# First attention: values kept in the array, weights scaled before the turns, gates turned

### What does this kernel compute?

```python
# first block: h = rms_norm(x) @ w_in gives q, k, v, branch gates, z and the MLP gates
p = softmax(q k^T * scale - slope * dist)      # masked; eight NSA heads (selected and
o = p @ v                                      # window branches), eight MoBA heads
oa = g_cmp * o_cmp + g_slc * o_slc + g_win * o_win
ya = oa * silu(za)                             # 256 tokens x 512
yb = ob * silu(zb)
m  = sigmoid(gA) * (ya @ w_branch_a) + sigmoid(gB) * (yb @ w_branch_b)
x  = x + post_norm(m @ w_o)
# a second block follows: context attention, latent attention, 16 experts
```

### Which lines change?

Each unit's weights are multiplied by the reciprocal sum (and the branch gate) after the exponentials and before they are turned: ScalarE scales one head's, VectorE the other's. The value products have the values as the stationary operand, one head in each half of the columns, so the output comes with features in the partitions and 256 tokens in the free dimension. The z tiles and the compressed branch are computed in the same layout, with the columns of W6 and the rows of WA put in the order of the head pairs. The four turns of y go away; ScalarE makes the high part of y and VectorE the low part from the full value. In products with two outputs the loop over quarters of the weights is now outside the loop over outputs.

```diff
@@ schedule
         if name in ROUND_AFTER:
             r = ROUND_AFTER[name]
+            if 0 <= r - 1 < len(UNITS):
+                out.append(("normalise", r - 1))
             if r < len(UNITS):
                 out.append(("score", r))
...
-        if name == "cO1":
+        if name == "gA10":
             out.append(("ya", 0))
+        if name == "gA01":
+            out.append(("ya low", 0))
         if name == "gA11":
             out.append(("yb", 0))
+            out.append(("yb low", 0))
@@ ScalarE
+                elif kind == "normalise":
+                    u = n
+                    eng.wait_ge(unit_recips, u + 1)
+                    for q in range(TOK):
+                        k = spn[:, u % 2, 0, P * q:P + S * q]
+                        ins = act.activation(k, k, ACT.Copy, scale=rc[:, u, q:q + 1])
+                    ins.then_inc(p_scaled_a, 1)
...
+                    copy(high, full, None, 0.5).then_inc(y_high, 1)
@@ parts_product
-                for i, o in enumerate(outs_):
-                    for c in range(chunks):
-                        if not last and i == 0 and c % 2 == 0:
-                            eng.wait_ge(split_v, 4 * k + quarter + c // 2 + 1)
-                        for n, (a, b) in enumerate(((0, 0), (0, 1), (1, 0))):
-                            ins = pe_.matmul(o, lhs(a, c, i), rhs(b, c, i), start=(c == 0 and n == 0),
-                                             stop=(c == chunks - 1 and n == 2))
-                        if last and i == len(outs_) - 1 and c % 2 == 1 and c < chunks - 1:
-                            ins.then_inc(part_used, 1)
+                for c in range(0, chunks, 2):
+                    if not last:
+                        eng.wait_ge(split_v, 4 * k + quarter + c // 2 + 1)
+                    for i, o in enumerate(outs_):
+                        for d in (c, c + 1):
+                            for n, (a, b) in enumerate(((0, 0), (0, 1), (1, 0))):
+                                ins = pe_.matmul(o, lhs(a, d, i), rhs(b, d, i), start=(d == 0 and n == 0 and i == 0),
+                                                 stop=(d == chunks - 1 and n == 2 and i == len(outs_) - 1))
+                    if last and c < chunks - 2:
+                        ins.then_inc(part_used, 1)
@@ TensorE
-                elif name[:3] in ("yaT", "ybT"):
-                    eng.wait_ge(ya_ready if name[1] == "a" else yb_ready, 1)
-                    turn_tiles(name, (oa if name[1] == "a" else ob)[:, int(name[3]), :])
...
                 elif kind == "turn":
                     u = n
-                    eng.wait_ge(exps, u + 1)
+                    eng.wait_ge(p_scaled_a, u + 1)
+                    eng.wait_ge(p_scaled_v, u + 1)
...
-                    for b in range(2):
-                        c = HD * b if typ != MOBA else HD * (2 * j + b)
-                        o = VB[:, 128 * b:128 * b + 128]
-                        pr = ptn[:, u % 2, b, :]
-                        pe_.matmul(o[:, 0:64], pr[:, 0:P], v[:, 0, c:c + HD], start=True, stop=True)
-                        pe_.matmul(o[:, 64:128], pr[:, P:2 * P], v[:, 0, c:c + HD], start=True, stop=False)
-                        ins = pe_.matmul(o[:, 64:128], pr[:, 2 * P:3 * P], v[:, 1, c:c + HD], start=False, stop=True)
+                    for t, a in ((0, 0), (1, P)):
+                        for b in range(2):
+                            c = HD * b if typ != MOBA else HD * (2 * j + b)
+                            ins = pe_.matmul(VB[HD * b:HD * b + HD, a:S], v[:, t, c:c + HD],
+                                             ptn[:, u % 2, b, S * t:S * t + S - a], start=(t == 0), stop=(t == 1),
+                                             tile_position=(0, HD * b))
@@ VectorE
+            def unit_normalise(u):
+                kind, j = UNITS[u]
+                eng.wait_ge(exps, u + 1)
...
+                eng.wait_ge(unit_recips, u + 1)
+                for q in range(TOK):
+                    k = spn[:, u % 2, 1, P * q:P + S * q]
+                    ins = dve.tensor_scalar(k, k, rc[:, u, 2 + q:3 + q], None, ALU.mult)
+                ins.then_inc(p_scaled_v, 1)
...
+                if kind == NSA:
+                    ins = dve.tensor_copy(oa[:, j, :], o)
+                elif kind == WIN:
+                    ins = dve.tensor_tensor(oa[:, j, :], oa[:, j, :], o, ALU.add)
+                else:
+                    ins = dve.tensor_tensor(ob[:, j, :], zb[:, j, :], o, ALU.mult)
```

More of the change, by code:

```diff
@@ L130 @@
 N_VEC = 16
-VEC_AFTER = {"wa10": [0], "ybT1": [1], "cxT11": [2, 3, 4, 5], "wb00": [6, 7], "mT00": [8, 9], "wo00": [10, 11, 12, 13], "cc0": [14, 15]}
+VEC_AFTER = {"wa00": [0], "wa10": [1], "cxT11": [2, 3, 4, 5], "wb00": [6, 7], "mT00": [8, 9], "wo00": [10, 11, 12, 13], "cc0": [14, 15]}
 VEC_LOADS = {"W9": [0, 1], "M7": [2, 3], "W11": [4, 5], "WO0": [6, 7, 8, 9], "C1": [10, 11], "WO1": [12, 13, 14, 15]}
@@ L334, in build @@
         eg = view(mo, 0, 2048, "p (t d) -> p t d", t=TOK)
-        oa = view(mo, 2048, 1024, "p (t d) -> p t d", t=TOK)
-        ob = view(mo, 3072, 1024, "p (t d) -> p t d", t=TOK)
+        oa = view(mo, 2048, 1024, "p (j s) -> p j s", j=4)
+        ob = view(mo, 3072, 1024, "p (j s) -> p j s", j=4)
         qaT = view(qk, 0, 1024, "p (j s) -> p j s", j=4)
@@ L340, in build @@
         kbT = view(qk, 3072, 1024, "p (j s) -> p j s", j=4)
-        za = view(zz, 0, 1024, "p (t d) -> p t d", t=TOK)
-        zb = view(zz, 1024, 1024, "p (t d) -> p t d", t=TOK)
+        za = view(zz, 0, 1024, "p (j s) -> p j s", j=4)
+        zb = view(zz, 1024, 1024, "p (j s) -> p j s", j=4)
         vSW = view(vv, 0, 512, "p (t i d) -> p t i d", t=TOK, i=2)
@@ L356, in build @@
         kcD = view(vc, 3520, 32, "p (g n) -> p g n", g=2)
-        vcD = view(vc, 3552, 512, "p (g d) -> p g d", g=2)
+        vcD = view(vc, 3552, 256)
         cB = view(vc, 4064, 256)
@@ L539, in build @@
         c_vec = sem("c_vec")
+        p_scaled_a = sem("p_scaled_a")
+        p_scaled_v = sem("p_scaled_v")
+        unit_recips = sem("unit_recips")
         ya_ready = sem("ya_ready")
-        yb_ready = sem("yb_ready")
+        y_high = sem("y_high")
+        y_low = sem("y_low")
         m_ready = sem("m_ready")
@@ L853, in own @@
                 eng.wait_ge(act_step, steps[0])
+            eng.dma_start(ident[:, :], A["ident"]).then_inc(early_in, 16)
             eng.dma_start(gcol, A["norm_pre"]).then_inc(gain_in, 16)
-            eng.dma_start(ident[:, :], A["ident"]).then_inc(early_in, 16)
             def copy(dst, src, name=None, scale=1.0):
@@ L932, in _ @@
                     copy(ptn[:, u % 2, 0, :], TB[0][:, 0:CAUSAL]).then_inc(turned_a, 1)
+                elif kind in ("ya", "yb"):
+                    if kind == "ya":
+                        eng.wait_ge(ya_ready, 1)
+                    else:
+                        eng.wait_ge(outs, len(UNITS))
+                    high, full = ((yaT, oa), (ybT, ob))[kind == "yb"]
+                    copy(high, full, None, 0.5).then_inc(y_high, 1)
                 elif kind == "dense":
@@ L967, in _ @@
                         dst = za if name[1] == "a" else zb
-                        act.activation(dst[:, int(name[2]), :], D_(name)[:, :], ACT.Tanh, scale=0.5)\
-                           .then_inc(tanhs, 1)
+                        i = int(name[2])
+                        act.activation(dst[:, 2 * i:2 * i + 2, :], D_(name)[:, :].rearrange("p (j s) -> p j s", j=2), ACT.Tanh,
+                                       scale=0.5).then_inc(tanhs, 1)
                     elif name[:2] in ("gA", "gB"):
@@ L1355, in dense @@
                     done(turned_products(name, "W1", 256 * i, i == 1), name)
-                elif name[:2] in ("va", "vb", "za", "zb", "gA", "gB"):
+                elif name[:2] in ("za", "zb"):
+                    i = int(name[2])
+                    begin(name)
+                    done(turned_products(name, {"za": "W6", "zb": "W7"}[name[:2]], 256 * i, i == 1), name)
+                elif name[:2] in ("va", "vb", "gA", "gB"):
                     t = int(name[2])
-                    sl = {"va": "W2", "vb": "W5", "za": "W6", "zb": "W7", "gA": "W8", "gB": "W10"}[name[:2]]
+                    sl = {"va": "W2", "vb": "W5", "gA": "W8", "gB": "W10"}[name[:2]]
                     if name[:2] in ("gA", "gB") and name[3] == "1":
@@ L1405, in dense @@
                     kept(eng, "cP")
-                    q = int(name[2])
                     begin(name)
-                    for g in range(2):
-                        ins = pe_.matmul(D_(name)[:, 256 * g:256 * g + 256], cPT[:, 2 * q + g, :], vcD[:, g, :],
+                    for k in range(2):
+                        ins = pe_.matmul(D_(name)[:, S * k:S * k + S], vcD[:, P * k:P * k + P], cPT[:, int(name[2])::2, :],
                                          start=True, stop=True)
                     done(ins, name)
-                elif name[:3] in ("yaT", "ybT"):
```

(58 more changed lines are left out.)

### What does the profiler show before the change?

One profiled execution on the slowest core, in us unless ns is written; L12 is line 12 of the kernel. 1 busy time (PEld: TensorE's weight loads), 2 busy tenths in 40 slices (PEclk: granted clock), 3 DMA queues, 4 the chain that ended last, 5 costly groups with the idle time before them and its releaser, 6 DMA issues.

```text
span 632.1 us, 8828 instructions
## 1 busy us (share of the span) xinstructions
PE 568.5 (90%) x3510; PEld 372.4 (59%) x3510; DVE 298.7 (47%) x701; ACT 213.9 (34%) x453; POOL 38.9 (6%) x68
## 2 busy tenths in 40 slices
PE   8999999999999999999998999999989765675685
PEld 7988977777867887868774444455443411321232
DVE  2556467675668977774747766234220100100002
ACT  3345443654523622665337754131110100100002
POOL 2000000000000000010004433000000000000000
PEclk9999999999999999999999999999999997897899
DMA  9984965659679887435658333768999999999994
GB/s 358 331 284 166 378 272 199 255 227 383 268 311 432 321 302 290 173 113 234 245 242 336 163 101 134 311 244 324 399 430 427 425 428 426 428 423 431 426 419 175
DMA packets 23069, 193.36 MB, mean 306 GB/s; under 512 B 4211, under 2 KB 5619, under 8 KB 11253
## 3 DMA queue, kind: packets, MB, share of 16 engines
q1 hardware_dynamic: 21732, 190.11, 75.4%
q0 software_dynamic: 288, 1.57, 0.6%
q10 hardware_dynamic: 1008, 1.12, 0.6%
HBM read 191.21 MB, written 1.06 MB: 304 GB/s over the span
## 4 chain that ended last, share of the span: by engine, by line
PE 65%; DMA 20%; DVE 6%; ACT 3%; SPq 2%; issue 1%; POOL 1%; ACTq 0%; POOLq 0%; DVEq 0%
PE bank L1240 27%; DMA ring<-in_stream 19%; PE bank L1904 6%; PE bank L1217 5%; PE bank L1228 5%; PE bank L1840 2%; PE bank L1286 2%; PE bank L1768 2%; PE bank L1703 2%; PE bank L1555 2%; PE bank L1826 2%; SPq L833 2%; PE bank L1616 1%; PE bank L1950 1%; PE bank L1662 1%
## 5 line engine op out<-in xcount | busy, mean ns | idle before, releaser
L1240 PE MATMUL bank<-weight_parts,u_parts 128*128 128x512 f32 (+1 forms) x384 | 116.5, 386 | 0.8 <-DVE weight_parts L2216 0.4
L1240 PEld LDWEIGHTS bank<-weight_parts,u_parts 128*128 128x128 f32 x384 | 69.9, 188 | 17.0 <-issue 2.7
L2216 DVE TENSOR_TENSOR weight_parts<-ring,weight_parts 128x1024 fp32r<-128x1024 f32 x56 | 66.5, 1222 | 23.9 <-ACT weight_parts L859 21.9
L859 ACT ACTIVATE weight_parts<-ring 128x1024 fp32r<-128x1024 f32 x56 | 57.2, 1055 | 14.5 <-PE bank L1240 14.1
L1240 PE MATMUL bank<-weight_parts,x_parts 128*128 128x512 f32 (+1 forms) x128 | 48.4, 378 | 0.0
L1240 PE MATMUL bank<-u_parts,weight_parts 128*128 128x256 f32 x192 | 36.5, 286 | 0.9 <-DVE weight_parts L2216 0.7
L1193 POOL TENSOR_TENSOR small<-small 128x1 f32<-128x1 f32 (+1 forms) x14 | 8.5, 608 | 417.8 <-DVE small L2649 200.0
L921 ACT ACTIVATE sp<-sp,small 128x128 f32<-128x128 f32 (+1 forms) x48 | 21.3, 444 | 32.0 <-DVE small L2125 32.0
L1240 PEld LDWEIGHTS bank<-u_parts,weight_parts 128*128 128x128 f32 x192 | 30.4, 191 | 2.4 <-issue 1.2
L1141 ACT ACTIVATE sp<-bank 128x512 f32<-128x512 f32 x4 | 2.4, 597 | 74.1 <-PE bank L1904 74.1
L2621 DVE SCALAR_TENSOR_TENSOR sp<-sp,bank 128x512 f32<-128x512 f32 x4 | 2.7, 685 | 52.2 <-ACT sp L1141 52.2
(11 more groups left out here) (367 smaller groups left out, 1064.1 us busy)
## 6 DMA issues: line engine op xcount, KB each, us to landing
ring<-in_stream SPq DMA_DIRECT2D x35, 2048.0 KB, 9.7
qk<-in_stream SPq DMA_DIRECT2D x9, 2048.0 KB, 12.5
parts<-in_stream SPq DMA_DIRECT2D x9, 2048.0 KB, 20.0
tabs<-in_stream SPq DMA_DIRECT2D x6, 2048.0 KB, 17.1
mo<-in_stream SPq DMA_DIRECT2D x5, 2048.0 KB, 26.9
vvc<-in_stream SPq DMA_DIRECT2D x5, 2048.0 KB, 30.0
ring<-in_stream SPq DMA_DIRECT2D x6, 1024.0 KB, 6.4
vvc<-in_vecs SPq DMA_DIRECT2D x12, 512.0 KB, 8.6
```

The source lines that it names most:

```text
L859: ins = act.activation(dst, src, ACT.Copy, scale=scale)
L1240: ins = pe_.matmul(o, lhs(a, c, i), rhs(b, c, i), start=(c == 0 and n == 0), stop=(c == chunks - 1 and n == 2))
L2216: dve.tensor_tensor(quarter(low, name, q), quarter(slot(name), name, q), quarter(high, name, q).bitcast(F32), ALU.subtract).then_inc(split ...
```

### What were the times without the change?

| | before |
|---|---|
| median of 3 runs | 634.29 us (631.79 to 634.8) |
| span of the profiled execution | 632.1 us |
| PE busy | 568.5 us (90%) |
| DVE busy | 298.7 us (47%) |
| ACT busy | 213.9 us (34%) |
| chain: PE, DMA, DVE, ACT | 65%, 20%, 6%, 3% |
| chain, products of parts (L1240) | 27% |
| HBM read | 191.21 MB |

### Did it help?

Slower: a run takes 3.1% more time than it did.

The changed kernel takes 653.43 us (median of 4, 650.7 to 656.83) against 634.54 us: 3.1% slower, ratio 1.0311 with a 95% interval of 1.027 to 1.0351.

What follows compares the result with a forecast made beforehand. TensorE was taken to set the pace in the first attention. Stalls of 19 us less 7.5 won gave +11; with 3 to 5 us hidden, the forecast was 641.0 us against 634.54 before, range 631.5 to 647.0.

Steps and rivals of the forecast that it cites:

- the stalls: First attention: turns wait for scaling reached only after the dense tile's eviction, sometimes also the last quarter's split; 19 us lost.
- The gain of 7.5 us: First attention: won by wider value products, no turning of y and fewer waits, less what turned gates give back; 7.5 us.
- The value products: First attention: six small products become four wide ones in column-half pairs, saving 0.4 to 0.5 us a round, 6 in twelve.
- The turned gates: First attention: a turned tile of 48 products takes 5.75 us instead of 5.56, giving back 0.8 us of the gain.
- Some of it will hide in waits for weights and in later stages: Beyond the first attention: waits for weights and later stages set partly by DMA absorb 3 to 5 us of the loss.
- The prediction's own first sentence: First attention: TensorE sets the pace with short waits, so time won or lost there reaches the end nearly whole.
- The strongest way that was named to the other side: First attention: only four boundary rounds stall, value products gain twice the allowance; 11 us loss against 14, ending at 631.5 us.

Runs made afterwards that it cites:

- late scaling in the old layout: Kernel before the change, plus only the weight scaling ahead of the turns, placed where the change has it; value products, outputs, gates and y turns as before: 670.45 us, ratio 1.0552.

### Why was the prediction right in its direction and too small?

The main cause: TensorE's turns of each unit's weights now wait for a scaling that stands late in the ordered work of ScalarE and VectorE. That is 20.2 us of waits, and with the same scaling moved ahead of the tile and its splits the kernel took 626.6 us instead of 653.4, which is 1.3% faster than before the change (0.9872, 0.9846 to 0.9897).

- **Slower, by the place of the scaling: right.** The prediction gave the stalls 19 us; the trace has 20.2. It put 2.6 to 3.3 us at four rounds in which the split of a slot's last quarter comes in between, 1.5 at two and 0.8 to 1.0 at five; the trace has 2.5 to 3.3 at four, 1.5 and 2.0 at two and 0.5 to 1.7 at five. With the scaling moved ahead in the six rounds at a slot's end alone, 5.1 us of waits were left and the kernel took 632.6 us. The Trainium skill says in "PSUM — Partial Sum Buffer", Engine vs sequencer instructions, that the queues of ScalarE and VectorE are strictly first in, first out; the trace agrees: VectorE took up the reciprocal at 153.0 us, directly behind the split that ended at 152.4 and the gates' product, though the exponentials it needs had been ready since 145.3.
- **The gain of 7.5 us: right.** With the waits gone the kernel was 7.2 us faster by the medians, 8 us by the ratio, and 7.3 us ahead in the trace at the end of the first attention (the same run of 48 products starts at 186.99 against 194.28 us). The value products took 0.80 us against 1.28 before, 5.8 us in twelve rounds where 6 had been allowed. The turned gates gave back 1.3 us and not 0.8: the four tiles took 5.74 to 5.95 us (with the scaling ahead) against 5.48 to 5.57. The Trainium skill says in "TensorEngine Tiling (Array Packing)", Key Properties, that different tiles of the array load and multiply in parallel; the trace agrees: in the changed kernel the two products of a pair start 0.01 us apart (118.80 and 118.81 us, then 119.07 and 119.08), and the four take 0.80 us, near the 0.85 of the four score products in two row halves. What the new order of quarters gives by itself was not tried.
- **"Some of it will hide in waits for weights and in later stages", 3 to 5 us: wrong.** This step failed first. After the first attention the changed kernel is 20.2 us behind, as the same run of 72 products of the next stage shows (kernel before, then after):

```profile
281.39 14.71 PE bank L1240 x72
```

```profile
301.56 14.73 PE bank L1262 x72
```

At the end it is 19.6 us behind, so 0.6 us was made up. The prediction's own first sentence, that time lost here reaches the end nearly whole, was the right one. The three long transfers on which the chain of the last stage rests took 37.1, 41.1 and 29.1 us, against 36.8, 41.3 and 29.8 before: they moved with the loss and took up next to none of it.
- **The lower clock: left out, 6 to 7 us.** This is the larger part of the miss. The prediction took every row at the speed it had before, and gave no reason. Filling the waits with turns that nobody reads, and leaving the waits themselves, brought the kernel from 653.4 to 647.5 us (7.0 us by the place of the same row in the two traces) and the granted clock from 60 to 195 us from 0.94 to 1.00. The slow rows of the changed kernel come to 7 to 8 us by my sum: turns of 1.54 us against 0.88, value products of 1.48 against 0.80, compressed outputs of 3.56 against 1.93, one tile of 6.57 against 5.76. The Trainium skill warns in "TensorE: Matmul & The Clock Gate", HAM oscillation — how this bites in real kernels, that gaps in TensorE's work cost the full clock, and counts half of the throttled time as the loss; the trace agrees, with value products of 1.48 us at a granted clock of 0.50 and of 0.80 at 1.00.

So the sum is: 20.2 us of waits and 6 to 7 of clock, less 7 to 8 gained, about +19, as measured. The forecast had 19 less 7.5 and took 4 off for what would hide. It came out 12.4 us low: 6 to 7 are the clock, 4 what was to hide, and 1 the waits.

The strongest way that was named to the other side, that only four rounds at a slot's end stall for 11 us and the value products gain twice the 6 us, did not hold in either half. Those four rounds did wait 11.5 us, but the seven others waited 8.7 us more, and the value products gained 5.8 us.

### What carries over to other kernels?

A step that a bottleneck engine needs must be looked at by its place in the in-order queues of the engines that do it, not by when its inputs are ready: here the inputs were ready several microseconds before, and moving the scaling, two small operations on each of two engines in a round, ahead of the tile and its splits was worth 27 us of 653. When a change makes TensorE wait again and again for 2 to 3 us, price the products behind the wait at the lower clock too; here that added about a third to the waits. And before a loss on an engine that sets the pace is said to hide later, look whether the later stages start by that engine.

### What did the runs show of the hardware?

In the changed kernel the clock was lower for a while after each of the five waits of 2.0 to 3.3 us, and after none of the six of 0.5 to 1.7 us. It shows in the work behind the wait: after the wait that ended at 178.78 us the turns took 0.98 us, the value products 1.48 and the following tile 6.45 instead of 5.69. Not each long wait did it at once: after the one that ended at 153.96 us turns and value products took 0.87 and 0.80 us, and only the products from 155.64 on were slow (3.56 us). The length of the wait alone does not decide it. In the changed kernel a wait of 1.68 us ended at 142.41 us, and the turns, value products and tile behind it took 0.88, 0.80 and 5.96 us, full speed. In the kernel with the scaling ahead at slot ends only, a wait of the same 1.68 us stood before slow rows, with a granted clock of 0.80 from 129.3 to 138.0 us. In its chain:

```profile
128.38 0.81 ACT sp L944 x2
...
129.23 1.44 PE bank L1240 x6
130.67 1.48 PE bank L1670 x8
132.15 6.25 PE bank L1264 x48
```

With late scaling in the old layout 22.1 us of waits came with 14.5 us of other loss, most of it in rows at the lower clock; in the new layout 20.2 us of waits came with 6 to 7. So the sum of the waits does not tell what the clock costs beside them; what does was not found here.
